# Opening of a fused block in two halves of the contraction

**Profile.** One profiled execution on the slowest core, in us unless ns is written; L12 is line 12 of the kernel. 1 busy time (PEld: TensorE's weight loads), 2 busy tenths in 40 slices (PEclk: granted clock), 3 DMA queues, 4 the chain that ended last, 5 costly groups with the idle time before them and its releaser, 6 DMA issues.

```text
span 2615.0 us, 31445 instructions
## 1 busy us (share of the span) xinstructions
PE 2538.5 (97%) x12268; PEld 2095.2 (80%) x12268; DVE 2110.4 (81%) x2103; ACT 1456.9 (56%) x1254; POOL 170.5 (7%) x181
## 2 busy tenths in 40 slices
PE   7999999999999999799999999999999999999997
PEld 3777889988877878568888888888888888888885
DVE  5675247678889656899989989989998998998997
ACT  4522236532120212357777777777777777777776
POOL 0011000011111000000000000000000000000002
PEclk9999999999999999899999999999999999999999
DMA  8798654554567634499999999999999999999996
GB/s 302 268 319 312 209 137 116 182 173 142 165 200 229 227 113 183 182 358 411 385 390 385 366 395 390 369 386 391 376 376 393 385 365 396 388 373 386 391 374 256
DMA packets 198262, 793.97 MB, mean 304 GB/s; under 512 B 17928, under 2 KB 65416, under 8 KB 128161
## 3 DMA queue, kind: packets, MB, share of 16 engines
q1 hardware_dynamic: 164324, 693.82, 70.3%
q0 software_dynamic: 32480, 96.50, 11.8%
q10 hardware_dynamic: 1310, 1.64, 0.3%
HBM read 719.79 MB, written 67.91 MB: 301 GB/s over the span
## 4 chain that ended last, share of the span: by engine, by line
PE 55%; DVE 2%; issue 0%; DMA 0%; ACT 0%; POOL 0%; DVEq 0%; ACTq 0%
PE moe_ps_gate L2600 19%; PE moe_ps_y L2590 18%; PE moe_ps_up L2600 16%; PE moe_ps_h L2551 1%; DVE moe_w_lo L2712 1%; PE moe_ps_x L2541 1%; DVE moe_where L2723 0%; DVE moe_rows L2725 0%; DVE moe_best L2722 0%; PE moe_ps_gate L2566 0%; DMA out<-raw 0%; ACT moe_w_hi L2645 0%; DVE raw L2821 0%; DVE moe_ht_lo L2782 0%; DVE moe_h L2777 0%
## 5 line engine op out<-in xcount | busy, mean ns | idle before, releaser
L2712 DVE TENSOR_TENSOR moe_w_lo<-raw,moe_w_hi 128x2048 fp32r<-128x2048 f32 x518 | 1185.1, 2291 | 142.4 <-ACT moe_w_hi L2645 138.8
L2645 ACT ACTIVATE moe_w_hi<-raw 128x2048 fp32r<-128x2048 f32 x518 | 994.1, 1919 | 390.3 <-PE moe_ps_gate L2600 145.2
L2600 PE MATMUL moe_ps_gate<-moe_w_hi,moe_xt_hi 128*128 128x512 f32 x744 | 294.1, 395 | 0.0
L2600 PE MATMUL moe_ps_gate<-moe_w_hi,moe_xt_lo 128*128 128x512 f32 x744 | 290.5, 390 | 0.0
L2600 PE MATMUL moe_ps_gate<-moe_w_lo,moe_xt_hi 128*128 128x512 f32 x744 | 289.7, 389 | 0.0
L2600 PE MATMUL moe_ps_up<-moe_w_hi,moe_xt_hi 128*128 128x512 f32 x624 | 249.5, 400 | 0.0
L2600 PE MATMUL moe_ps_up<-moe_w_hi,moe_xt_lo 128*128 128x512 f32 x624 | 243.8, 391 | 0.0
L2600 PE MATMUL moe_ps_up<-moe_w_lo,moe_xt_hi 128*128 128x512 f32 x624 | 243.1, 390 | 0.0
L2590 PE MATMUL moe_ps_y<-moe_w_hi,moe_ht_hi 128*128 128x512 f32 x700 | 216.1, 390 | 3.7 <-DVE moe_ht_lo L2782 3.7
L2590 PE MATMUL moe_ps_y<-moe_w_hi,moe_ht_lo 128*128 128x512 f32 x700 | 215.8, 390 | 0.0
L2590 PE MATMUL moe_ps_y<-moe_w_lo,moe_ht_hi 128*128 128x512 f32 x700 | 215.7, 389 | 0.0
(11 more groups left out here) (391 smaller groups left out, 3828.5 us busy)
## 6 DMA issues: line engine op xcount, KB each, us to landing
raw<-in_w_moe SPq DMA_DIRECT2D x528, 1024.0 KB, 7.3
hyena_g_parts<-gw_d POOLq DMA_DIRECT2D x64, 512.0 KB, 4.8
proj_w_mod<-in_w_mod SPq DMA_DIRECT2D x32, 512.0 KB, 7.2
gw_d<-proj_g_parts POOLq DMA_DIRECT2D x16, 1024.0 KB, 7.4
w_in<-in_w_in SPq DMA_DIRECT2D x12, 1024.0 KB, 8.0
attn_table<-in_na_table SPq DMA_DIRECT2D x16, 576.0 KB, 5.6
norm_w_mod<-in_w_mod SPq DMA_DIRECT2D x16, 512.0 KB, 10.8
proj_g_raw<-in_w_in SPq DMA_DIRECT2D x16, 512.0 KB, 9.0
```

Of the source, the lines that this page charges most:

```text
L2600: mm = pe.matmul(ps, hp[:, e % 2, k, :], wp[:, r, :], start=(k == 0 and x == 0), stop=(k == KD - 1 and x == 2))
L2645: act.activation(w_hi[:, g % PARTS], raw[:, g % RAW], ACT.Copy).then_inc(hi_ready, 1)
L2712: dve.tensor_tensor(w_lo[:, g % PARTS], raw[:, g % RAW], w_hi[:, g % PARTS].bitcast(F32), ALU.subtract).then_inc(lo_ready, 1)
```

**Old kernel.**

| what | value |
|---|---|
| median of 3 runs | 2618.19 us (2616.63 to 2618.78) |
| the profiled execution's span | 2615.0 us |
| TensorE (PE) busy | 2538.5 us, 97% of the span |
| VectorE (DVE) busy | 2110.4 us, 81% |
| ScalarE (ACT) busy | 1456.9 us, 56% |
| PE share of the chain that ended last | 55% |

**Task.**

```python
mod_x = silu(c) @ w_mod + b_mod            # (6 * 1024); mod_c from c_ctx alike
sh1, sc1, g1, sh2, sc2, g2 = split(mod_x, 6)
hx = rmsnorm(x, norm1_g) * (1 + sc1) + sh1     # x is (1024 tokens, 1024)
zx = hx @ w_in + b_in                      # w_in is (1024, 5120)
# filters of the long convolution: two small layers with a sine each
h = sin(freq * (feats @ w1 + b1)); h = sin(freq * (h @ w2 + b2))
```

**Patch.** The chunks are loaded and multiplied in the order 0, 2, 1, 3, and the two pieces of `x` follow the first chunk. Columns are formed in two halves: after two chunks those for k 0 to 3, after all four those for k 4 to 7. Steps 0 and 1 run before the products of the fourth chunk, step 2 before its columns, and step 3 behind them. The reduction of the second sine's argument, with its sine, moves from before the first step to between subtractions 3 and 4. Of row tiles 4 to 7, two are squared by ScalarE and two by VectorE, all between steps 3 and 4; their inverse roots and all four normalisations follow subtraction 4. The buffer of the chunks gets room so that each half lies under the tiles written later; the accumulators of the first unit change places in PSUM.

```diff
+        MOD_ORDER = (0, 2, 1, 3)
+        HALF_K = KD // 2
+        COLS_FIRST, COLS_ALL = 2, 5
 ...
 # sync engine: loads
-                for n in range(NC):
+                for n in MOD_ORDER:
                     for q in range(PIECES):
                         load_piece(n, q)
-                    if n < 2:
-                        sp.dma_start(x_raw[:, 2 * n:2 * n + 2, :], x_src[:, 2 * n:2 * n + 2, :]).then_inc(x_in[0], 16)
+                    if n == 0:
+                        for x in range(2):
+                            sp.dma_start(x_raw[:, 2 * x:2 * x + 2, :], x_src[:, 2 * x:2 * x + 2, :]
+                                         ).then_inc(x_in[(0, 3)[x]], 16)
 ...
 # TensorE
+                def turn_columns(half):
+                    pe.wait_ge(mod_row_ready, 2 * half + 2)
+                    flat = mod_rows_sb[:].rearrange("j n c -> j (n c)")
+                    for w in range(2):
+                        for x in range(HALF_K):
+                            k = KD * w + HALF_K * half + x
+                            mm = pe.transpose(ps_col[:, 2 * k:2 * k + 2], flat[:, k * P:(k + 1) * P], ident[0:2, 0:2])
+                    mm.then_inc(turned_in, 1)
+
+                def first_step(n):
                     if n and n + 2 < CTX_FILL:
                         turn(n + 2)
                     k, th = fills[n]
                     pe.wait_ge(lo_done, n + 1)
                     for c in range(CH_UNIT):
                         latent_step(0, c, k, (th,))
+
+                pe.wait_ge(silu_ready, 1)
+                early_products(0)
+                pe.wait_ge(mlp_sin, 1)
+                mlp(w2[:], hidden)
+                early_products(1)
+                pe.wait_ge(cols_ready, 1)
+                turn_columns(0)
+                pe.wait_ge(mlp_arg, 2)
+                for x in range(3):
+                    turn(x)
+                early_products(2)
+                pe.wait_ge(lo_ready, 1)
+                first_step(0)
+                first_step(1)
+                early_products(3)
+                first_step(2)
+                pe.wait_ge(cols_ready, COLS_FIRST)
+                turn_columns(1)
+                first_step(3)
+                for _ in range(WARM_FILL):
+                    pe.transpose(ps_early[:, 0, 0:P], ident[:], ident[:])
+                for n in range(HALF_K, CTX_FILL):
+                    first_step(n)
 ...
 # ScalarE
+                square(0)
+                square(1)
                 act.wait_ge(mlp_arg, 1)
                 act.activation(hidden[:], arg[:], ACT.Sin).then_inc(mlp_sin, 1)
-                for t in range(4):
-                    square(t)
+                square(2)
+                square(3)
                 rooted(0)
-                act.wait_ge(mlp_arg, 2)
-                act.activation(hidden[:], arg[:], ACT.Sin).then_inc(mlp_sin, 1)
                 split(0)
-                act.wait_ge(cols_ready, 4)
+                act.wait_ge(cols_ready, COLS_FIRST)
                 for n in range(CTX_FILL):
+                    if n == HALF_K:
+                        act.wait_ge(mlp_arg, 3)
+                        act.activation(hidden[:], arg[:], ACT.Sin).then_inc(mlp_sin, 1)
+                        square(4)
+                        square(5)
+                        act.wait_ge(cols_ready, COLS_ALL)
                     fill(n)
-                    if n == 4:
+                    if n == 5:
                         rooted(1)
 ...
 # VectorE
                 sine_argument(0)
+                reduced()
                 early_row(0)
                 sine_argument(1)
+                scales(0)
                 early_row(1)
-                scales(0)
                 for t in range(4):
                     normed(t)
 ...
+                columns(0)
                 split(0)
                 early_row(2)
-                early_row(3)
 ...
                 for n in range(CTX_FILL):
+                    if n == HALF_K:
+                        reduced()
+                        early_row(3)
+                        dve.memset(ones[:], 1.0).then_inc(cols_ready, 1)
 ...
+                        columns(1)
 ...
+                        dve.wait_ge(x_in[1], 16)
+                        for t in (6, 7):
+                            dt.then_wait(dve.tensor_tensor_reduce(conv[:, 0], x_raw[:, t, :], x_raw[:, t, :], 1.0, 0.0,
+                                                                  ALU.mult, ALU.add, ss[:, t:t + 1]))
                     low(n)
-                    if n < 4:
 ...
-                    if n == 3:
+                    if n == 4:
                         scales(1)
-                    if n >= 4 and n < 8:
-                        normed(n)
+                        for t in range(4, 8):
+                            normed(t)
```

More of the change, by code:

```diff
@@ L198, in norm_and_project @@
             f = Maker(nc, first, "norm_")
-            arg, turns = (f.sb(n, [FC, T]) for n in ("arg", "turns"))
+            f.sb("room_w", [P, 2 * T])
             mod_rows_sb = f.sb("mod_row", [2, NC, 512])
@@ L209, in norm_and_project @@
             ss, var, root, inv, tmp = (f.sb(n, [P, NT]) for n in ("ss", "var", "root", "inv", "tmp"))
-            f.sb("room", [P, 2112 + PIECES * 2 * 512])
+            f.sb("room", [P, 152])
+            arg, turns = (f.sb(n, [FC, T]) for n in ("arg", "turns"))
+            f.sb("room_conv", [P, 2112 + PIECES * 2 * 512 - 152 - 2 * T])
             x_raw = f.sb("x_raw", [P, NT, D], side="right")
@@ L241, in norm_and_project @@
         small_in, SMALL = sems("small_in"), 16 * 14
-        x_in = [sems(f"x_in{n}") for n in range(3)]
+        x_in = [sems(f"x_in{n}") for n in range(4)]
         mlp_ps, mlp_arg, mlp_sin = (sems(n) for n in ("mlp_ps", "mlp_arg", "mlp_sin"))
@@ L259, in norm_and_project @@
         AFTER_PIECE = 16
-        WARM_ROW, WARM_FILL = 6, 10
+        WARM_FILL = 6
+        MOD_ORDER = (0, 2, 1, 3)
+        HALF_K = KD // 2
+        COLS_FIRST, COLS_ALL = 2, 5
         CHUNK_IN = 16 * PIECES
@@ L279, in bank, with place @@
             return first_use[u] + (2 * th + c if u == 0 else 2 * c + th)
+        def place(n):
+            return (n ^ 2 if n < 4 else n) % BANKS
         with nc.Block() as block:
@@ L339, in _ @@
                 sp.dma_start(a["hidden_d"], hidden[:]).then_inc(keep["kept"], KEPT_HIDDEN)
-                sp.wait_ge(cols_ready, 4)
+                sp.wait_ge(cols_ready, COLS_ALL)
                 load_mod(0, 0)
@@ L445, in bank_free @@
                     if n >= BANKS:
-                        pe.wait_ge(evacuated, n - BANKS + 1)
+                        pe.wait_ge(evacuated, max(n - BANKS + 1, 4))
                 def latent_step(u, c, k, halves):
@@ L453, in latent_step @@
                         for th in halves:
-                            mm = pe.matmul(ps[:, bank(u, c, th) % BANKS, :], w, h[:, k, th * 512:(th + 1) * 512],
+                            mm = pe.matmul(ps[:, place(bank(u, c, th)), :], w, h[:, k, th * 512:(th + 1) * 512],
                                            start=(k == 0 and first), stop=(k == KD - 1 and last))
@@ L473, in context @@
                             for x, (w, h) in enumerate(((w_hi, h_hi), (w_hi, h_lo), (w_lo, h_hi))):
-                                mm = pe.matmul(ps[:, n % BANKS, c * CTX:(c + 1) * CTX], w[:, s, k, c * P:(c + 1) * P],
+                                mm = pe.matmul(ps[:, place(n), c * CTX:(c + 1) * CTX], w[:, s, k, c * P:(c + 1) * P],
                                                h[:, k, T:W], start=(k == 0 and x == 0), stop=(k == KD - 1 and x == 2))
@@ L482, in value_products @@
                     if half is None:
-                        out = ps[:, n % BANKS, :].rearrange("p (s c) -> p s c", s=2)
+                        out = ps[:, place(n), :].rearrange("p (s c) -> p s c", s=2)
                     else:
-                        out = ps[:, n % BANKS, half * UNIT:(half + 1) * UNIT]
+                        out = ps[:, place(n), half * UNIT:(half + 1) * UNIT]
                     for k in range(KD):
@@ L495, in _, with early_products @@
                 mlp(w1[:], feats)
[L496 to L499, removed]
+                def early_products(x):
+                    n = MOD_ORDER[x]
+                    if x >= 2:
+                        pe.wait_ge(mod_row_ready, x - 1)
                     if n < NC - 1:
@@ L506, in _ @@
                             k = 2 * q + r
-                            mm = pe.matmul(ps_early[STRIP * r:STRIP * r + 2, n % 2, :], c_silu[:, k, :], w_early[:, n, q, r, :],
+                            mm = pe.matmul(ps_early[STRIP * r:STRIP * r + 2, x % 2, :], c_silu[:, k, :], w_early[:, n, q, r, :],
                                            start=(q == 0), stop=(q == PIECES - 1))
                         mm.then_inc(piece_used, 1)
[L510 to L528, removed]
+                def turn_columns(half):
[7 more added lines that the diff above has]
+                def first_step(n):
```

(73 more changed lines are left out.)

**Effect.** About level: a run takes 0.20% more time than it did.

The changed kernel takes 2623.53 us (median of 20 runs) against 2618.64 us for the kernel before (20 runs): 4.9 us more, ratio 1.0020 with a 95% interval of 1.0014 to 1.0026. The profiled execution's span is 2619.4 us against 2615.0 us.

A forecast was written before the change was run, and what follows sets the result against it. The prediction took the start of the first unit's step 8 to set the end: near 67 us at best against 61.8, plus about 2 us at a lower clock, 5 to 10 us lost, likeliest 7.5, giving 2625.5 us, range 2620.0 to 2630.5.

The forecast's parts named there:

- The opening's loss passes to the end: After the first weight unit TensorE is busy without a gap, so what the opening gains or loses reaches the end.
- The fourth chunk lands near 38 us and step 0 begins at 40 to 41 us: Opening: the fourth chunk's landing stays near 38 us, while step 0 begins near 40 to 41 us, against 45.5.
- the products at 3.60 us: TensorE, before step 0: the third chunk's products, taken at 3.60 us from the profile before.
- The chain through VectorE: Second half, fixed order: subtraction 3 ends at 44 to 47 us, squares 54 to 57, step 5 begins 61 to 64.
- Step 8 begins at 61.8 us in the kernel before: First unit, baseline: step 8 begins at 61.8 us, after a wait for the last normalised row tile.
- 67 at best: Changed kernel: step 8 begins near 67 us at best, after steps 5, 6 and 7 at 1.83 us each.
- Another 2 us at the lower clock after the idle stretch before step 5: TensorE idles about four microseconds before step 5; a passage at lower granted clock follows, worth about 2 us.
- The sum, 7.5 us likeliest: Whole kernel: 5 to 10 us lost, likeliest 7.5.
- within 0.2%: Whole kernel: the outcome that the time stays within 0.2% of the time before, chance 0.18.
- slower: Whole kernel: the outcome that the change makes it slower, chance 0.70.
- The rival, a later stage that absorbs two of them: Full clock, shortest links: 5 us lost, later idle time absorbs two, ending at 2621 us; no chance of its own.

**Why the kernel became slower, and where the prediction failed.**

The opening is the time from TensorE's first transpose to the first matmul of the second unit; it is 71.3 us in the kernel before and 74.8 us in the changed one, one trace of each. Subtraction n is VectorE's part of step n, and the last columns are the shift and scale of k 4 to 7.

The main cause: between the last columns and steps 5 and 6 the change puts a serial chain on VectorE (two squares, the inverse roots, four normalisations, then subtraction 5), and it makes these columns 11.1 us later (44.6 against 33.5 us after the first transpose). They are late because the steps that run ahead are put in front of the fourth chunk's products although that chunk has landed: in the trace of the changed kernel its last piece was issued at 26.0 us and landed 11.5 us later, near 38 us, and the products began at 45.33 us. So these steps fill no wait for data. Some 1.9 us of the delay are the reduction of the sine's argument, which VectorE was still running when the products had ended (48.93 us; the row additions began at 50.80 us).

Step 0 begins 2.7 us earlier, step 5 5.4 us later, and the second unit 3.6 us later. With VectorE's chain alone relieved (reduction, squares and roots early, normalisations spread) the opening came back by 3.1 us and the kernel took 2618.94 us. With the fourth chunk's products also put back ahead of step 0 it came back by another 2.3 us, and the kernel took 2615.23 us, 0.9991 of the kernel before (0.9982 to 1.0000). The products put back with the chain left as it is were not run, so what the late columns cost by themselves stays open.

How much of it is the order of VectorE's queue is shown by one line: with subtraction 5 moved ahead of the roots and normalisations, the opening was 1.5 us shorter and the kernel took 2620.83 us. In the changed kernel that subtraction had its input at 56.75 us and ran at 61.97 us, though VectorE stood idle from 56.69 to 58.30 us, waiting for ScalarE's root. The Trainium skill (TensorE: Matmul & The Clock Gate, "Architectural detail") says that VectorE's queue is strictly first in, first out; the trace agrees, with these 5.2 us and the idle time in them.

Step by step:

- *The opening's loss passes to the end.* It held as far as the traces can tell: TensorE is busy throughout from 100 to 300 us, and the 3.6 us of the opening are most of the measured 4.9 us (3.7 to 6.8 by the interval). The other 1.3 us is not explained; the stages behind the opening scatter by 3.4 us between the traces of eight kernels.
- *The fourth chunk lands near 38 us and step 0 begins at 40 to 41 us.* The first part held, by the landing above; and in the kernel with its products put back ahead of step 0 they ran without a wait at about 40 us. By these two forecast times alone, step 0 fills no wait for that chunk, and the prediction did not draw this from them. Step 0 began at 41.94 us. The term that was too small is the products at 3.60 us: those of the second chunk in line took 5.11 us and of the third 4.38 us, partly at the lower clock (granted 0.77 from 24 to 30 us, 0.80 from 35 to 40 us), and VectorE's row additions waited for both, 5.02 and 4.33 us.
- *The chain through VectorE.* It held link by link: subtraction 3 ended at 46.2 us (44 to 47 predicted), the squares at 55.9 us (54 to 57), step 5 began at 62.71 us (61 to 64). Counted from the first transpose, each is 0.84 us later on the clock of the kernel before, and subtraction 3 then lies just outside.
- *Step 8 begins at 61.8 us in the kernel before.* This step failed. The prediction read it from the transposes at 61.41 us, which waited for the last normalisation. They stand two steps ahead of their own step, so they precede step 6, which is what began at 61.80 us. Step 8 of the kernel before begins at 65.44 us, that of the changed kernel at 68.17 us, in keeping with the prediction's "67 at best". The loss is the difference of these, 2.7 us on the traces' own clocks, or 3.6 us with the 0.84 us by which this execution's inputs came earlier. Set against 61.8 us it was counted two steps, 3.6 us, too high.
- *Another 2 us at the lower clock after the idle stretch before step 5.* This failed too: step 5 ran at 0.23 us a matmul. The lower clock came at 54 to 57 us instead (granted 0.51), between steps 3 and 4, and the 3.23 us wait before step 5 followed it, so it cost step 5 nothing. Over 24 to 64 us both kernels were granted the same share, as the windows below show. Nor does the clock explain the timed loss: executions with a mean granted clock of 0.991 took 2621.8 us in the changed kernel (mean of 5) and 2617.0 us in the kernel before (mean of 8), and those with 0.990 took 2622.9 us (5) and 2619.1 us (10).
- *The sum, 7.5 us likeliest.* Measured 4.9 us, just under the forecast 5 to 10 and on the border between "within 0.2%" (chance 0.18) and "slower" (0.70). The direction and the chain were right; the baseline and the clock made the likeliest loss half as large again as the measured one. That the forecast came this near is in part luck: with the right baseline and no clock term, the forecast chain (step 5 at 61 to 64 us, then three steps at 1.83 us) gives step 8 at 66.5 to 69.5 us and a loss of 1.1 to 4.1 us, and 1.3 us of the measured one come from no step that it names. The rival, a later stage that absorbs two of them, did not show: what follows the opening took 1.7 us more, within its scatter.

The first matmul of step 8, in the kernel before and in the changed one:

```profile
65.44 0.48 PE L454 MATMUL proj_ps<-h_hi,proj_w_hi 128*128 128x512 f32 x1
```
```profile
68.17 0.48 PE L464 MATMUL proj_ps<-h_hi,proj_w_hi 128*128 128x512 f32 x1
```

Windows of TensorE, first of the kernel before, then of the changed one (stretch, its length, busy, granted clock, DMA share, GB/s):

```profile
24.00:64.00 40.00, 31.16 (x156) 0.87 0.82 298
```
```profile
24.00:64.00 40.00, 29.45 (x138) 0.88 0.78 277
```

The granted clock is equal to 0.01; TensorE's busy time is 1.7 us less in the same 40 us.

**What to carry to other kernels.**

Work pulled ahead of what needs a load pays only if the load is still missing when that work can start; compare the landing time with the earliest start before splitting anything. When work is pulled ahead, look at what it is put in front of: here it delayed the small products on which the longest chain of another engine hangs. Where an engine takes its work in order, as VectorE did here, put the operation for which another engine waits ahead of work that is needed two steps later. And count which step a prefetching wait belongs to before taking it as a baseline.

**What the runs showed of the hardware.**

The granted clock fell at different places in runs with the same instructions. In two kernels that are identical up to step 4 (both with the reduction early, one with 24 extra transposes behind step 4), the products of the second chunk in line were granted 0.78 and the stretch of steps 0 and 1 1.00 in one, and 1.00 and 0.72 in the other. In both, a matmul of 512 columns came every 0.43 us at the lower level and every 0.23 us at the higher. The Trainium skill (TensorE: Matmul & The Clock Gate, "Wait — 56ns, not 53.3ns?") gives 426.7 and 215.7 ns for back-to-back matmuls of this size at 1.2 and 2.4 GHz; the traces agree with the first and lie some 15 ns above the second. A wait alone did not settle which level came next: after 3.30 us of waiting for subtraction 5 the matmuls came 0.43 us apart in the kernel with the reduction early, and after 3.23 us 0.23 us apart in the changed kernel.

The timed executions of the changed kernel follow the clock: the one with a mean granted clock of 0.987 took 2629.38 us, the two with 0.992 took 2619.97 and 2620.20 us.

The release of the first transpose by the small inputs scattered from 8.1 to 9.4 us in the eight traces. A difference of a microsecond between two traces must first be freed of it.
